# An expert-choice MoE layer on one core: row gathers issued one expert further ahead, with the block transposes moved from gate/up pair 5 to pair 7

**Trace summary.** The page is one execution under the profiler, slowest core; times in us unless marked ns, Lnnn a source line. Parts: engine busy times, 40 slices in busy tenths (PEclk is TensorE's granted clock), DMA queues, the critical chain, the costliest instruction groups (busy, mean ns, idle before and its releaser), DMA issues. The chain is left out here.

```text
span 1977.2 us, 31219 instructions
## 1 busy us (share of the span) xinstructions
PE 1841.0 (93%) x11326; PEld 1635.5 (83%) x11326; DVE 1488.1 (75%) x2320; ACT 1052.3 (53%) x1494; POOL 429.6 (22%) x417
## 2 busy tenths in 40 slices
PE   6999999998999999989979999999999999899996
PEld 6888878887689987768869888898888898888985
DVE  4445778898876679887677777778778777677787
ACT  4333348986732433685336545556555555445475
POOL 1000002214910100334222113222112222112220
PEclk9999999999999999999889999999999999999998
DMA  6333220000142333013457667777667777667787
GB/s 207 103 116 123 94 88 1 1 1 33 55 160 107 146 103 111 26 33 129 181 163 259 230 224 231 243 242 255 224 244 243 244 244 237 208 216 240 265 275 273
DMA packets 63780, 325.15 MB, mean 164 GB/s; under 512 B 9360, under 2 KB 15632, under 8 KB 33488
## 3 DMA queue, kind: packets, MB, share of 16 engines
q1 hardware_dynamic: 46640, 265.55, 38.1%
q0 software_dynamic: 17056, 58.47, 10.1%
HBM read 287.55 MB, written 34.87 MB: 163 GB/s over the span
## 5 line engine op out<-in xcount | busy, mean ns | idle before, releaser
L2641 PE MATMUL psum<-xT,whi_x 128*128 128x384 f32 x1024 | 299.8, 364 | 11.0 <-DVE ur L2087 11.0
L2641 PE MATMUL psum<-xT,whi 128*128 128x384 f32 x1024 | 294.9, 360 | 4.5 <-DVE xT L2155 4.5
L2081 DVE TENSOR_TENSOR wlo_x<-wraw_x,whi_x 128x2048 fp32r<-128x2048 f32 x96 | 219.0, 2282 | 74.4 <-ACT whi_x L1323 74.4
L2642 PE MATMUL psum<-xT,wlo_x 128*128 128x192 f32 x1024 | 258.5, 252 | 0.0
L2642 PE MATMUL psum<-xT,wlo 128*128 128x192 f32 x1024 | 257.0, 251 | 0.0
L2171 PE MATMUL psum<-ht_hi,whi 128*128 128x512 f32 (+1 forms) x624 | 237.4, 380 | 9.3 <-DVE ht_lo L1405 6.5
L2172 PE MATMUL psum<-ht_lo,whi 128*128 128x512 f32 (+1 forms) x624 | 235.0, 377 | 0.0
L2173 PE MATMUL psum<-ht_hi,wlo 128*128 128x512 f32 (+1 forms) x624 | 234.7, 376 | 0.0
L2081 DVE TENSOR_TENSOR wlo<-wraw,whi 128x2048 fp32r<-128x2048 f32 x94 | 213.4, 2283 | 18.5 <-ACT whi L1323 18.5
L2641 PEld LDWEIGHTS psum<-xT,whi_x 128*128 128x128 f32 x1024 | 194.9, 190 | 12.6 <-DVE ur L2087 12.4
L2642 PEld LDWEIGHTS psum<-xT,wlo_x 128*128 128x128 f32 x1024 | 198.4, 194 | 0.0
(11 more groups left out here) (407 smaller groups left out, 4286.7 us busy)
## 6 DMA issues: line engine op xcount, KB each, us to landing
wraw<-moe_chunks SPq DMA_DIRECT2D x96, 1024.0 KB, 5.2
wraw_x<-moe_chunks SPq DMA_DIRECT2D x96, 1024.0 KB, 5.3
wraw<-w_in_chunks SPq DMA_DIRECT2D x36, 1024.0 KB, 4.9
wraw<-w_out_chunks SPq DMA_DIRECT2D x8, 1024.0 KB, 5.4
xin<-x POOLq DMA_DIRECT2D x12, 512.0 KB, 5.5
acc_scratch<-x POOLq DMA_DIRECT2D x12, 512.0 KB, 2.9
h_scratch<-h POOLq DMA_DIRECT2D x12, 512.0 KB, 3.7
fin<-acc_scratch SPq DMA_DIRECT2D x11, 512.0 KB, 10.5
```

The lines of the kernel that those rows point to most:

```text
L2081: tt(moe_lo[i % 4], moe_raw[i % 4].rearrange("p (k n) -> p k n", k=KT), moe_hi[i % 4].bitcast(F32), ALU.subtract).then_inc(w_lo_done, 1)
L2641: mm(bank[:, 0:2 * TOK], hi[:, k, cols], xT[:, k, :], start=(k == 0), stop=False)
L2642: last = mm(bank[:, 0:TOK], lo[:, k, cols], xT[:, k, 0:TOK], start=False, stop=(k == KT - 1))
```

**Starting point.**

| what | value |
| --- | --- |
| time, median of 3 (lowest to highest) | 1984.92 us (1984.77 to 1987.0) |
| profiled execution: its own time / its span | 1979.0 us / 1977.2 us |
| PE (TensorE matmul) busy | 1841.0 us, 93% |
| PEld (TensorE weight load) busy | 1635.5 us, 83% |
| DVE (VectorE) busy | 1488.1 us, 75% |
| ACT (ScalarE) busy | 1052.3 us, 53% |
| POOL (GpSimd) busy | 429.6 us, 22% |
| mean DMA rate | 164 GB/s |
| mean granted TensorE clock | 0.978 of full speed |

**Task.**

```python
def expert_choice_ffn(x, w_router, w_gate, w_up, w_down):
    ...
    logits = jnp.einsum('td,de->te', xf, w_router, preferred_element_type=jnp.float32)
    aff = jax.nn.softmax(logits, axis=-1)
    gate, idx = lax.top_k(aff.T, cap)
    xe = xf[idx]
    hid = jax.nn.silu(jnp.einsum('ecd,edf->ecf', xe, w_gate)) * jnp.einsum('ecd,edf->ecf', xe, w_up)
    ye = jnp.einsum('ecf,efd->ecd', hid, w_down) * gate[..., None].astype(x.dtype)
    out = jnp.zeros_like(xf).at[idx.reshape(-1)].add(ye.reshape(-1, d))
    return out.reshape(b, s, d)
```

**Change tried.** GpSimd gathers the rows of expert 1 before its loop, and in its step for expert e those of expert e + 2, before the scatter of e. VectorE turns the blocks at the end of step 7, behind the low halves of `hid`, and writes the next indices there; its two low halves of `xT` both come in step 10. ScalarE makes the high half of the sample rows in step 8 and that of the prompt rows in step 9, behind the first evictions of the down product.

```diff
--- before.py
+++ after.py
@@ -835,8 +835,8 @@
 
 
 
-            def gather(e1, first=False):
-                pool.wait_ge(adds_done, 1 if first else e1 * 2)
+            def gather(e1, first=False, second=False):
+                pool.wait_ge(adds_done, 1 if first else 2 if second else e1 * 2 - 1)
                 pool.wait_ge(idx_ready, 2 if first else e1 + 2)
                 pool.tensor_tensor(pmark[:, 0:1], pmark[:, 1:2], pmark[:, 2:3], ALU.add).then_inc(adds_done, 1)
                 for g in range(0 if first else 4):
@@ -849,12 +849,13 @@
                                             ).then_inc(xp_in, 16)
 
             def expert(e):
-                pool.wait_ge(x_turned, e * 2 + 2)
-                gather(e + 1)
+                if e is not LATE:
+                    pool.wait_ge(x_turned, e * 2 + 4)
+                    gather(e + 2)
                 pool.wait_ge(cur_ready, e + 1)
                 pool.wait_ge(ys_done, e * 2 + 3)
                 pool.wait_ge(yp_done, e * 2 + 2)
-                pool.wait_ge(adds_done, e * 2 + 3)
+                pool.wait_ge(adds_done, e * 2 + (3 if e is LATE else 4))
                 if e is LATE:
 
                     for i in range(4):
@@ -873,6 +874,8 @@
 
             gather(0, True)
             pool.dma_start(gain[:, :], gains[2]).then_inc(gain_in, 16)
+            pool.wait_ge(x_turned, 2)
+            gather(1, second=True)
             with pool.Fori(0, LATE) as e:
                 expert(e)
             expert(LATE)
@@ -1333,9 +1336,6 @@
                         for ft in range(2):
                             act.wait_ge(hm_done, e * 8 + 2 + f0 + ft + 1)
                             act.activation(hid[:, f0 + ft, 0:TOK], hm[:, ft, :], ACT.Copy).then_inc(hhi_done, 1)
-                    if j == 7 and not last:
-                        act.wait_ge(tile_done, e * TILES + 2 + 16)
-                        sample_hi(e + 1)
                     if unrolled:
                         final_stage(e, j)
                     if j in (9, 11) and last:
@@ -1363,6 +1363,9 @@
                         act.activation(ye_s[:, half * BLK:(half + 1) * BLK], bank_s, ACT.Copy,
                                        scale=gcur_s[:, 0:1]).then_inc(ys_done, 1)
                     if j == 8 and not last:
+                        act.wait_ge(tile_done, e * TILES + 2 + 16)
+                        sample_hi(e + 1)
+                    if j == 9 and not last:
                         prompt_hi(e + 1)
 
             prompt_hi(0)
@@ -2050,17 +2053,6 @@
 
             def expert(e, last, unrolled=True):
                 for j in range(ECH):
-                    if j == 0 and not last:
-
-                        dve.wait_ge(xs_in, e * 64 + 64)
-                        dve.wait_ge(xp_in, e * 32 + 32)
-                        next_indices(e + 1)
-                    if j == 5 and not last:
-
-                        dve.wait_ge(xhi_done, e * 2 + 2)
-                        dve.wait_ge(xlo_done, e * 2 + 2)
-                        turned_sample(e + 1)
-                        turned_prompt(e + 1)
                     if j == 7 and last:
 
                         dve.wait_ge(ys_done, e * 2 + 1)
@@ -2102,11 +2094,18 @@
                             tt(hid[:, f, 256:384], hm[:, ft, 0:P], hid[:, f, 0:P].bitcast(F32), ALU.subtract)
                             tt(hid[:, f, 192:256], hm[:, ft, P:TOK], hid[:, f, P:TOK].bitcast(F32), ALU.subtract
                                ).then_inc(hlo_done, 1)
-                    if j == 8 and not last:
+                    if j == 7 and not last:
+
+                        dve.wait_ge(xhi_done, e * 2 + 2)
+                        dve.wait_ge(xlo_done, e * 2 + 2)
+                        turned_sample(e + 1)
+                        turned_prompt(e + 1)
+                        if e is not LATE:
+                            next_indices(e + 2)
+                    if j == 10 and not last:
                         dve.wait_ge(xhi_done, e * 2 + 3)
                         tt(xT[:, :, TOK:TOK + P], xts[:, :, :], xT[:, :, 0:P].bitcast(F32), ALU.subtract
                            ).then_inc(xlo_done, 1)
-                    if j == 9 and not last:
                         dve.wait_ge(xhi_done, e * 2 + 4)
                         tt(xT[:, :, TOK + P:2 * TOK], xtp[:, :, :], xT[:, :, P:TOK].bitcast(F32), ALU.subtract
                            ).then_inc(xlo_done, 1)
@@ -2151,6 +2150,7 @@
                         ts(a, a, gcur_p[:, 0:1], None, ALU.mult).then_inc(yp_done, 1)
 
             turned_prompt(0)
+            next_indices(1)
             dve.wait_ge(xhi_done, 2)
             tt(xT[:, :, TOK + P:2 * TOK], xtp[:, :, :], xT[:, :, P:TOK].bitcast(F32), ALU.subtract).then_inc(xlo_done, 1)
             dve.wait_ge(w_lo_done, MOE_CHUNK + 2)
```

**Predicted.** TensorE was taken to set the pace of the experts; 32 us from its pause before the down product plus perhaps 4 us of smaller waits made 36 us, from 1984.9 to 1949 us, range 1935 to 1970.

**Effect.** Faster: a run takes 3.3% less time than it did.

| | before | after |
| --- | --- | --- |
| median time | 1984.85 us (1978.7 to 1987.0) | 1918.48 us (1917.52 to 1921.62) |
| ratio after to before | | 0.967, 95% interval 0.965 to 0.970 |
| profiled execution: time / span | 1979.0 / 1977.2 us | 1918.47 / 1916.7 us |
| PE busy | 1841.0 us, 93% | 1822.1 us, 95% |
| DVE busy | 1488.1 us | 1488.0 us |

The change saves 66 us; forecast were 36. VectorE does the same work, but TensorE is busy 19 us less with the same 11,326 products. Up to the experts nothing moved: the SiLU table of the first expert is loaded at 1005.71 us before and at 1005.38 us after. So all of the gain lies in the experts. Of thirteen executions of the kernel before that ran beside the first four kernels of the experiments, twelve took 1978.2 us (mean granted clock 0.977) to 1995.4 us (0.967), and one, which no comparison here uses, 2489.9 us at 0.664.

A forecast was written before the change was run, and what follows sets the result against it.

The forecast's parts named there:

- TensorE waits before the down product for VectorE's late reduction of the last up tiles: Before each down product: pause falls from 2.93 to 0.8 us, saving 2.1 us for each of 15 experts, 32 us.
- VectorE, at about 4 us a step against TensorE's 4.5, stays level: Gate and up steps: VectorE needs about 4 us, TensorE 4.5, so VectorE has its split done when the last tile ends.
- Stalls inside the tiles and small waits in the second part: Gate and up tiles and down-weight splits: fewer TensorE waits for a late VectorE, perhaps 4 us saved in all.
- No other term: Whole kernel: 32 us at the pause plus perhaps 4 us of smaller waits, 36 us, from 1984.9 to 1949 us.
- The other side: Crowded second part of an expert: work 3 us late in 15 experts, 45 us of waits, about 1994 us; slower 0.04.

The follow-up runs named there:

- the first four kernels of the experiments: Transposes moved without earlier gathers, 1919.46 us; earlier gathers only, 1922.46 us; kernel before with its pause filled, 1976.11 us; kernel after with VectorE delayed, 1966.37 us.

**Why the prediction was too small, though it named the right pause.**

The kernel got faster by 66 us, from 1984.85 to 1918.48 us. The main cause: VectorE no longer stands waiting for gathered rows in the middle of an expert's gate and up tiles, so that TensorE's pause before the down product shrank from 3.1 to 0.7 us, and with the short pause TensorE's granted clock, which had fallen for a few microseconds to 0.50 (1.2 of 2.4 GHz) in six of twelve experts, stayed at 1.00 in all of them. The prediction said 1949 us, with a range of 1935 to 1970.

- *TensorE waits before the down product for VectorE's late reduction of the last up tiles; taking VectorE's wait for the gathered rows and its transposes out of the middle of the gate and up tiles leaves 0.8 us of pause.* Right. The pause is 0.73 us, and over the whole of the experts this wait fell from 41.8 to 13.1 us, 28.7 where the prediction had 32.
- *VectorE, at about 4 us a step against TensorE's 4.5, stays level.* Right, and there was more room than this: with the earlier gathers alone and the transposes left in step 5 the kernel took 1922.5 us, for VectorE made up those 2.0 us by the last tile. With the transposes moved and the gathers left as they were it took 1919.5 us. Either part does nearly the whole job, which the prediction, with both in one sum, did not see; what had to go was the wait for the DMA, and the two parts are two ways to be rid of it.
- *Stalls inside the tiles and small waits in the second part add perhaps 4 us.* Too small. TensorE's waits inside the gate and up tiles for a late VectorE alone fell from 11.0 us to none, 7 us more than this term.
- *No other term: 36 us is the whole sum.* This is the step that failed: the sum had waits only and took TensorE's speed as given, though the profile before showed a mean granted clock of 0.978. TensorE's busy time for the same 11,326 products fell by 18.9 us, which the prediction put at nothing; with 28.7 at the pause and 11.0 inside the tiles this makes 58.6 of the 60.5 us between the two profiled executions. In twelve experts laid side by side, 50.3 us were saved: 28.7 at the pause, 6.4 inside the tiles, and 15.2 in which TensorE was busy longer for the same 4034 products. Of these 15.2 us, 12.3 are clock: six of the twelve experts had a dip, a stretch at a granted clock of 0.50, and after the change none has. The other 2.9 are 0.24 us in every one of the twelve, with a dip or without. The kernel with the earlier gathers alone still has them, together with weight loads that wait for VectorE's split of down weights, 4.5 us in twelve experts; the kernel with the moved transposes alone has neither.

  That the clock's part comes from the pauses is shown from both sides. With the old pause filled by products of constants, the twelve experts ran at 1.00 and the kernel before gained 13 us (1989.0 to 1976.1), its down products starting no earlier. With VectorE delayed in the kernel after until the pause was 3.0 us again, the dips came back: 1966.4 us, of which the twelve experts had 27.5 us of wait and 12.5 us of slower products. With that pause filled as well, the dips went and the kernel took 1954.5 us.
- *The other side: the splits of down weights behind the transposes, or the low halves of the next rows, come 3 us late.* It did not happen. In the twelve experts of the kernel after TensorE waits for neither; the one wait for a down split that is left, 1.7 us, is in the last expert, which has no next rows, and was 2.2 us before. The first down half, over 9 us long, covered the 2.0 us of transposes.

The Trainium skill, page "TensorE: Matmul & The Clock Gate", section "Part 1: The HAM clock gate", says of this clock that "the default state is throttled, and activity releases the throttle". This trace agrees: after an idle stretch of 3.35 us the products ran at 0.50, and later at 1.00 again. The same page gives 426.7 and 215.7 ns from start to start of a 512-column product at the two levels; here it is 0.43 us at 0.50 (starts at 1164.15 and 1164.58 us), which agrees, and 0.23 us at 1.00 (1167.12 to 1167.35), a little longer than the page's figure. By these two intervals of the trace, a product that starts in a dip costs 0.2 us more.

What stays open: why one wait brings a dip and another does not. In the kernel before, a pause of 3.45 us had none behind it (the expert with a pause of 3.25 us that the prediction was read from had none either), and a wait of 2.37 us inside the tiles had one. With VectorE delayed so that every pause was 3.0 us, dips came in two experts running, then not in the next two, and so on. How short a wait must be to be safe is not shown either, except that 0.7 us was. The difference of the medians, 66 us, is 6 us over that of the two profiled executions. The executions of the kernel before scatter more than that, and the longer ones had the lower clock, 1978.2 us at 0.977 and 1995.4 us at 0.967, so that this too is probably clock; no profile of a long one is there to show it.

**What to carry to other kernels.**

An idle gap of TensorE can have two prices, the gap and the slower products behind it: before summing waits, compare TensorE's busy time of equal pieces of work at different granted clocks. Where an engine with little slack waits in the middle of a stage, look first at the wait and not at the work around it, as it may catch up the work by itself. If two halves of a change cure the same wait, their gains do not add: here each alone gave 62 to 65 of the 66 us.

**What the runs showed of the hardware.**

- Waits of TensorE of 1.9 to 3.5 us, before the down product or inside the tiles, were followed in some experts by a granted clock of 0.50, and in others not; pauses of 0.7 us never were, in 15 experts of each of three kernels. The fall came between the last part of the wait (0.81 granted over a pause of 3.0 us) and 1.3 us after its end (still 1.00 granted from 1752.7 to 1754.0 us, behind the wait of 2.37 us).
- Products of constants in the pause kept the clock at 1.00 through twelve experts in a row, in both kernels where they were tried. A product of f32 constants, 128 x 512, was two matmuls 0.43 us apart at full clock, so fillers must be sized by a trace.
- The lateness of the gathers was GpSimd's: in the kernel before, its six gathers stood behind a scatter that had to land, 4.2 us of wait, and took 11.5 us to issue (1372.00 to 1383.55 us); VectorE had the last of them at 1389.20 us.
